# Block sums of the compressed cache computed in the projection stage, and the triangular sum of stick-breaking attention as two products of a split operand

## The edit

Two things are changed. The gathers and sums of the compressed cache move to the POOL program of the projection stage: each group is now gathered in four parts of 512 elements per partition, four groups before each of the first three tile copies and four after, with buffers in parts of `TT` and `OT` that this stage does not use yet; the sums go to memory and come back in the second stage. The page addresses are computed by DVE in the projection stage. And in the second stage the softplus is split into a rounded high part and the rest (`float32r` both), and the triangular sum is two `float32r` products instead of one `float32` product; the score banks are four instead of three, and ACT and PE use them one unit later.

```diff
-        arena = sb1("arena", [128, KD * NP1])
+        arena = sb1("arena", [128, (KD - 1) * NP1])
+        W1_last = tail.enter_context(nc.sbuf_tensor("W1_last", [128, NP1], F32))
...
+            load(idx_c, RO_d, pt_in)
+            for s in range(4):
+                load(idx_pt[s:128:4, :], I["page_table"].rearrange("b j -> j b"), pt_in)
...
+            def cmp_gather(g):
+                if g >= 2:
+                    pool.wait_ge(cmp_half, 5 * (g - 1))
+                for q in range(4):
+                    G.indirect_dma_start(cmp_set[g % 2][:, q, :], None, cmp_caches[g % 2],
+                                         bass.IndirectOffsetOnAxis(ap=idx_cmp.bitcast(U32)[:, 4 * (g // 2) + q:4 * (g // 2) + q + 1], axis=0))\
+                     .then_inc(cmp_in[g % 2], 16)
+
+            def cmp_sum(g):
+                x = cmp_set[g % 2]
+                pool.wait_ge(cmp_in[g % 2], 64 * (g // 2 + 1))
+                at = 512 + 64 * (g % 8)
+                for n, (dst, a, b) in enumerate(((x[:, 0:2, :], x[:, 0:2, :], x[:, 2:4, :]), (x[:, 0, :], x[:, 0, :], x[:, 1, :]),
+                                                 (x[:, 0, 0:256], x[:, 0, 0:256], x[:, 0, 256:512]),
+                                                 (x[:, 0, 0:128], x[:, 0, 0:128], x[:, 0, 128:256]),
+                                                 (TT[:, 7 - g // 8, at:at + 64], x[:, 0, 0:64], x[:, 0, 64:128]))):
+                    G.tensor_tensor(dst, a, b, ALU.add).then_inc(cmp_half, 1)
+                    pool.wait_ge(cmp_half, 5 * g + n + 1)
+
+            pool.wait_ge(idx_ready, 1)
+            pool.wait_ge(kv_done, 2)
+            pool.wait_ge(xn_ready, 3)
+            cmp_gather(0)
+            cmp_gather(1)
+            for part in range(4):
+                if part:
+                    tile(part - 1)
+                for g in range(4 * part, 4 * part + 4):
+                    cmp_sum(g)
+                    if g + 2 < 2 * NB:
+                        cmp_gather(g + 2)
+            for a in range(2):
+                pool.dma_start(sums_d[:, a, :], TT[:, 7 - a, 512:1024]).then_inc(sums_out, 16)
+            pool.wait_ge(sums_out, 32)
+            with pool.Fori(3, NT) as i:
                 tile(i)
...
+            dve.wait_ge(pt_in, 80)
+            chain(V.tensor_scalar(idxf, idx_pt, 32.0, None, ALU.mult))
...
+            for b in range(NB):
+                last = V.tensor_scalar(idx_cmp[:, 4 * b:4 * b + 4], idx_c[:, 9:13], idxf[:, b:b + 1], None, ALU.add)
+            last.then_inc(idx_ready, 1)
...
-        zbank = lambda u: bank((0, 1, 5)[u % 3])
+        zbank = lambda u: bank((0, 1, 4, 5)[u % 4])
...
                     pe.wait_ge(S2["bdA"], t + 1)
-                    if x >= 3:
-                        pe.wait_ge(S2["a_ready"], x - 2)
+                    if x >= 4:
+                        pe.wait_ge(S2["a_ready"], x - 3)
...
-                    last = MM(zbank(v), K("negtri"), spu[v % 2], start=False, stop=True, skip_group_check=True)
+                    for part in (sp_hi, sp_lo):
+                        last = MM(zbank(v), negtri_r, part[v % 2], start=False, stop=(part is sp_lo), skip_group_check=True)
...
-                        act.wait_ge(S2["spA_ready"], u - 1)
+                        act.wait_ge(S2["R_ready"], u - 1)
                     chain(A(buf, z, ACT.Abs))
...
-                v = u - 1
+                v = u - 2
                 if 0 <= v < len(units):
                     act.wait_ge(S2["tri_done"], v + 1)
...
                     dve.wait_ge(S2["l_ready"], u + 1)
+                    chain(V.scalar_tensor_tensor(zab[u % 2], zbank(u), 0.0, zab[u % 2], ALU.max, ALU.add))
                     if u >= 2:
                         dve.wait_ge(S2["tri_done"], u - 1)
-                    V.scalar_tensor_tensor(spu[u % 2], zbank(u), 0.0, zab[u % 2], ALU.max, ALU.add)\
-                        .then_inc(S2["spA_ready"], 1)
-                    dve.wait_ge(S2["spA_ready"], u + 1)
+                    chain(V.tensor_copy(sp_hi[u % 2], zab[u % 2]))
+                    V.tensor_tensor(sp_lo[u % 2], zab[u % 2], sp_hi[u % 2].bitcast(F32), ALU.subtract).then_inc(S2["spA_ready"], 1)
```

More of the change, by code:

```diff
@@ L146, in row_offsets @@
     p = np.arange(128)[:, None]
-    return np.ascontiguousarray(np.concatenate([(p % 4) * 8 + np.arange(8)[None], p % 4], 1).astype(np.int32))
+    return np.ascontiguousarray(np.concatenate([(p % 4) * 8 + np.arange(8)[None], p % 4, (p % 4) * 4 + np.arange(4)[None]], 1).astype(np.int32))
 class Chain:
@@ L200, in build @@
         xm_d = nc.dram_tensor("normed_rows", [NCOL, D], F32).ap()
+        sums_d = nc.dram_tensor("block_sums", [128, 2, 512], F32).ap()
         slots_d = nc.dram_tensor("slot_rows", [NSLOT * 128, D], F32).ap()
@@ L228, in build @@
         idx_all = sb("page_rows", [128, 9 * NB], I32)
+        idx_cmp = sb("page_parts", [128, 4 * NB], I32)
         small = sb("small", [128, SMALL])
@@ L241, in build @@
         NGt = sb1("NGt", [128, NT, 12])
-        arena = sb1("arena", [128, KD * NP1])
-        W1 = arena[:, :].rearrange("p (j n) -> p j n", j=KD)
+        arena = sb1("arena", [128, (KD - 1) * NP1])
+        tail = first_stages.enter_context(ExitStack())
+        W1_last = tail.enter_context(nc.sbuf_tensor("W1_last", [128, NP1], F32))
+        W1_first = arena[:, :].rearrange("p (j n) -> p j n", j=KD - 1)
+        W1 = lambda j, at, w: W1_first[:, j, at:at + w] if j < KD - 1 else W1_last[:, at:at + w]
         wmem = TT[:, 0:4, :].rearrange("p a b -> p (a b)").rearrange("p (j n) -> p j n", j=KD)
@@ L322, in build @@
         first_in = [sem(f"first_in{n}") for n in range(3)]
+        pt_in, idx_ready, cmp_half, sums_out = (sem(n) for n in ("pages_in", "rows_ready", "sum_step", "sums_out"))
+        cmp_in = [sem(f"part_in{n}") for n in range(2)]
+        cmp_caches = [I[n][0].rearrange("n (s r) d -> (n s) (r d)", r=8) for n in ("cache_nsa_cmp_k", "cache_nsa_cmp_v")]
+        cmp_set = [TT[:, 0:4, 512:1024], OT[:, 4:8, 512:1024]]
+        idxf = OT[:, 7, 256:256 + NB]
+        idx_pt = OT[:, 7, 264:264 + NB].bitcast(I32)
+        idx_c = OT[:, 7, 272:272 + 13].bitcast(I32)
         w_chunk_in = [sem(f"w_chunk_in{n}") for n in range(5)]
@@ L358, in _ @@
             for c in range(NCH):
-                load(W1[:, :, c * CH:c * CH + CH], W1_d[:, :, c * CH:c * CH + CH], w_chunk_in[c])
+                load(W1_first[:, :, c * CH:c * CH + CH], W1_d[:, 0:KD - 1, c * CH:c * CH + CH], w_chunk_in[c])
+                load(W1_last[:, c * CH:c * CH + CH], W1_d[:, KD - 1, c * CH:c * CH + CH], w_chunk_in[c])
+            load(idx_c, RO_d, pt_in)
+            for s in range(4):
+                load(idx_pt[s:128:4, :], I["page_table"].rearrange("b j -> j b"), pt_in)
             sp_e.wait_ge(xn_ready, 1)
@@ L447, in _ @@
             pool.wait_ge(pool_done, 1)
-            with pool.Fori(0, NT) as i:
+            G = nc.gpsimd
+            def cmp_gather(g):
[31 more added lines that the diff above has]
+            with pool.Fori(3, NT) as i:
                 tile(i)
@@ L644, in _ @@
             mem_keys(1)
+            dve.wait_ge(pt_in, 80)
+            chain(V.tensor_scalar(idxf, idx_pt, 32.0, None, ALU.mult))
+            for b in range(NB):
+                last = V.tensor_scalar(idx_all[:, 9 * b:9 * b + 8], idx_c[:, 0:8], idxf[:, b:b + 1], None, ALU.add)
+            chain(last)
+            chain(V.tensor_scalar(idxf, idx_pt, 4.0, None, ALU.mult))
+            for b in range(NB):
+                last = V.tensor_scalar(idx_all[:, 9 * b + 8:9 * b + 9], idx_c[:, 8:9], idxf[:, b:b + 1], None, ALU.add)
+            chain(last)
+            chain(V.tensor_scalar(idxf, idx_pt, 16.0, None, ALU.mult))
+            for b in range(NB):
+                last = V.tensor_scalar(idx_cmp[:, 4 * b:4 * b + 4], idx_c[:, 9:13], idxf[:, b:b + 1], None, ALU.add)
+            last.then_inc(idx_ready, 1)
             def normed(i, R):
@@ L820, in project @@
                     for j in range(4 * (h % 2), 4 * (h % 2) + 4):
-                        last = MM(bank(PBANK[c])[0:R, 0:CH], hTs[:, j, 0:R], W1[:, j, c * CH:(c + 1) * CH],
+                        last = MM(bank(PBANK[c])[0:R, 0:CH], hTs[:, j, 0:R], W1(j, c * CH, CH),
                                   start=(j == 0), stop=(j == KD - 1))
@@ L827, in project_sample @@
                 pe.wait_ge(hts_ready, 3)
-                pe.wait_ge(w_chunk_in[c], 16)
+                pe.wait_ge(w_chunk_in[c], 32)
                 if c >= 3:
@@ L833, in project_sample @@
                         at = c * CH + s * (CH // 2)
-                        last = MM(bank(PBANK[c])[64 * s:64 * s + NB, 0:CH // 2], hTs[:, j, 0:NB], W1[:, j, at:at + CH // 2],
+                        last = MM(bank(PBANK[c])[64 * s:64 * s + NB, 0:CH // 2], hTs[:, j, 0:NB], W1(j, at, CH // 2),
                                   start=(j == 0), stop=(j == KD - 1), skip_group_check=True)
@@ L951, in build @@
         stage_over()
+        tail.close()
```

(41 more changed lines are left out.)

## The computation

```python
def stick_breaking(q, k, v, q_pos, k_pos):
    z = jnp.einsum('bqhd,bkhd->bhqk', q, k).astype(jnp.float32) * (q.shape[-1] ** -0.5)
    past = k_pos[None, :] < q_pos[:, None]
    log_keep = jnp.where(past, jax.nn.log_sigmoid(-z), 0.0)
    after = lax.cumsum(log_keep, axis=3, reverse=True) - log_keep
    a = jnp.where(past, jnp.exp(jax.nn.log_sigmoid(z) + after), 0.0)
    return jnp.einsum('bhqk,bkhd->bqhd', a.astype(v.dtype), v)

def compress_blocks(rows, pe, phi):
    return jnp.einsum('bnd,de->bne', jnp.mean(to_blocks(rows, CMP_BLOCK) + pe, axis=2), phi)

# layer_sample:
    gather = lambda c: c[page_table].reshape((b, past) + c.shape[2:])
    kc_all = jnp.concatenate([gather(c_ck), bi['kc']], axis=1)
    vc_all = jnp.concatenate([gather(c_cv), bi['vc']], axis=1)
    kcmp = rmsnorm(compress_blocks(kc_all, lp['nsa_pe_k'], lp['nsa_phi_k']), lp['nsa_kn_g'][0])
    vcmp = compress_blocks(vc_all, lp['nsa_pe_v'], lp['nsa_phi_v'])
```

## The kernel as it stood

| what | value |
|---|---|
| time, median of 3 runs | 2193.3 us (2185.49 to 2194.99) |
| profiled execution: its time / its span | 2188.89 us / 2187.1 us |
| mean granted TensorE clock | 0.934 |
| busy share PE / PEld / DVE / ACT / POOL | 88% / 61% / 39% / 25% / 20% |

### Profiler output for the unedited kernel

One profiled execution on the slowest core, in us unless ns is written; L12 is line 12 of the kernel. 1 busy time (PEld: TensorE's weight loads), 2 busy tenths in 40 slices (PEclk: granted clock), 3 DMA queues, 4 the chain that ended last, 5 costly groups with the idle time before them and its releaser, 6 DMA issues. The chain is left out here.

```text
span 2187.1 us, 26022 instructions
## 1 busy us (share of the span) xinstructions
PE 1929.6 (88%) x9870; PEld 1336.4 (61%) x9870; DVE 847.9 (39%) x1452; ACT 550.5 (25%) x1177; POOL 442.9 (20%) x536
## 2 busy tenths in 40 slices
PE   5899999967998996858999998999999579999991
PEld 2355555544656775337988787878544367777770
DVE  1433333332356665746666565522111511111114
ACT  2122322224565553522122121211000001111110
POOL 0000000002263440101133332311000043333313
PEclk9999999977998998988999999999999689999996
DMA  8110110002122112826455555534211099998116
GB/s 301 37 42 26 33 46 26 17 13 59 39 77 74 63 59 110 279 93 212 145 195 190 195 196 184 181 113 143 85 57 58 11 369 402 360 360 315 45 49 251
DMA packets 140998, 301.35 MB, mean 138 GB/s; under 512 B 28439, under 2 KB 92608, under 8 KB 127401
## 3 DMA queue, kind: packets, MB, share of 16 engines
q0 software_dynamic: 43840, 197.23, 24.4%
q1 hardware_dynamic: 97066, 102.85, 14.8%
HBM read 294.88 MB, written 36.59 MB: 152 GB/s over the span
## 5 line engine op out<-in xcount | busy, mean ns | idle before, releaser
L821 PE MATMUL PS<-arena,OT 128*128 128x492 f32 x640 | 280.0, 585 | 7.5 <-ACT small L506 7.5
L2095 PE MATMUL PS<-rows_high,gate_high 128*128 128x344 f32 x768 | 263.1, 343 | 15.6 <-DVE rows_low L2217 15.6
L2097 PE MATMUL PS<-rows_high,gate_low 128*128 128x344 f32 x768 | 249.4, 325 | 0.0
L2096 PE MATMUL PS<-rows_low,gate_high 128*128 128x344 f32 x768 | 249.4, 325 | 0.0
L821 PEld LDWEIGHTS PS<-arena,OT 128*128 128x128 f32 x640 | 118.9, 192 | 133.0 <-issue 120.9
L2095 PEld LDWEIGHTS PS<-rows_high,gate_high 128*128 128x128 f32 x768 | 148.5, 193 | 45.2 <-issue 39.1
L2096 PEld LDWEIGHTS PS<-rows_low,gate_high 128*128 128x128 f32 x768 | 148.1, 193 | 2.0
L2097 PEld LDWEIGHTS PS<-rows_high,gate_low 128*128 128x128 f32 x768 | 148.0, 193 | 0.0
L2766 DVE TENSOR_TENSOR small<-small,PS 128x256 f32<-128x256 f32 x32 | 13.5, 421 | 300.7 <-ACT small L2724 300.7
L2143 ACT ACTIVATE small<-PS 128x344 f32<-128x344 f32 x96 | 43.9, 457 | 337.3 <-PE PS L2101 337.3
L2036 POOL DMA_INDIRECT TT<-in_cache_sb_k,page_rows x64 | 61.4, 959 | 325.5 <-DVE TT L2188 278.2
(11 more groups left out here) (526 smaller groups left out, 3148.1 us busy)
## 6 DMA issues: line engine op xcount, KB each, us to landing
gate<-in_w_in SPq DMA_DIRECT2D x32, 512.0 KB, 5.8
slot_rows<-small SPq DMA_DIRECT2D x32, 512.0 KB, 3.5
arena<-in_w_in SPq DMA_DIRECT2D x5, 1968.0 KB, 19.2
OT<-in_x_prompt SPq DMA_DIRECT2D x8, 512.0 KB, 4.7
hT_scratch<-OT SPq DMA_DIRECT2D x8, 512.0 KB, 3.8
small<-in_w_branch SPq DMA_DIRECT2D x32, 128.0 KB, 7.4
arena_last<-in_x_prompt SPq DMA_DIRECT2D x8, 512.0 KB
normed_rows<-arena_last SPq DMA_DIRECT2D x8, 512.0 KB, 2.7
```

The lines of the kernel that those rows point to most:

```text
L821: last = MM(bank(PBANK[c])[0:R, 0:CH], hTs[:, j, 0:R], W1[:, j, c * CH:(c + 1) * CH], start=(j == 0), stop=(j == KD - 1))
L2095: MM(G, H[:, k, :], hTh[:, k, cols], start=(k == 0), stop=False)
L2096: MM(G, H[:, k, :], hTl[:, k, cols], start=False, stop=False)
L2097: MM(G, L[:, k, :], hTh[:, k, cols], start=False, stop=(k == KD - 1))
```

## Forecast, written ahead of the run

PE was taken to set the pace in the 36 stick-breaking units, at 3.60 us each. The terms 14 + 6 + 3 - 3 = 20 us gave 2173 us, expected between 2158 and 2187 us.

## Timing with the edit

Run time went down by 1.0%.

The kernel after takes 2173.0 us (median of 6 runs, 2161.1 to 2174.0) against 2193.2 us; the ratio is 0.9899 with a 95% interval from 0.9877 to 0.9921, so it is about 1% faster. The profiled execution has a span of 2171.6 us, 15.5 us less than that of before.

What follows compares the result with a forecast made beforehand.

Steps and rivals of the forecast that it cites:

- the split: Triangular sum in stick-breaking: two split products take 0.46 us against 0.86 us, about 0.4 us a unit, 14 us in all.
- DVE's copy and subtraction: Stick-breaking units: some 1.1 us more DVE work per unit, staying under the new pace of about 3.2 us.
- The banks: Stick-breaking score banks: the fourth takes the longer chain off the scores' wait; no gain of its own was counted.
- The start of the second stage: Without DVE's page-table wait and address work there, the first triangular product could start some 6 us sooner.
- Late queries: Second stage: POOL no longer makes a tile's queries late between its sums, about 3 us gained.
- The projection stage: Receives 16 sums and 64 gathers on POOL; slower DVE operations beside them may cost 3 us.
- four groups of POOL's work fit into a tile: Projection stage: four groups, some 45 to 50 us, fit into one tile of about 51 us.

## Looking back

### Why the total came out as predicted, and two of its terms did not

The forecast of 2173 us met the measured 2173.0 us, but part of that is luck: the cost in the projection stage was set five to seven times too low, and gains that the forecast did not count made up for it.

- **The main cause of the gain** is PE's work in the 36 units of stick-breaking (a unit is one tile of queries and one block of keys). A unit went from 3.60 us to 2.97 us. With the four banks and the later order alone, and one float32 product, it took 3.37 us, so the split product is worth 0.40 us a unit, 36 x 0.40 = 14 us, and the kernel without it took 2185.3 us, ratio 0.9968 against 0.9899 with it. The prediction had priced the split at 0.4 us a unit, scaling the spacing of such products in a later stage by their columns to 0.23 us each, and that held: the second of the two starts 0.23 us ahead of the next float32 product, and the four scores and the pair together take 1.43 us where the scores and one float32 product take 1.83 us. PE waited for DVE's copy and subtraction 0.2 us once in all units.
- **The banks were priced at nothing.** The prediction used the fourth bank only to say that the longer chain would not hurt. By the trace's pitch the banks and the later order take away PE's wait for ACT before the scores, 0.23 us a unit, 36 x 0.23 = 8 us. The times with and without them, both with one float32 product, do not separate that from noise (ratios 0.9968 and 0.9982).
- **The start of the second stage** was priced at 6 us. From the stage's first instruction to the first triangular product it took 16.4 us before and takes 10.7 us now: 5.7 us. The page table and the addresses no longer stand there.
- **Late queries** (POOL preparing a tile's queries too late, because it was adding) were priced at 3 us. Behind the start of the units the trace of before shows 1.5 us of PE idle for POOL, and that of after none; the term was too large.
- **The projection stage** was priced at 3 us for slower DVE operations and cost 16 to 22 us in three profiles with the same code in that stage (519.5 and twice 525.5 us against 503.3 us). This is the step that failed. That four groups of POOL's work fit into a tile held, but closely: with a tile's copies they took 49.7 us (130.34 to 180.05 us), the tiles of before are 47.6 to 48.0 us and not the 51 us that the prediction took, and it was beside tiles stretched to 52.5 us and more that POOL waited 2.7 us or longer for ACT before every tile copy. What was not weighed is where DVE's slowed operations stand: on the chain of each tile that PE waits for. With the four wide additions of each group left out and all gathers kept, the stage took 505.1 us, each tile 48 us, and the whole kernel 2151.2 us, ratio 0.9830. So the wide additions are the cost; in the tile that was looked at they give two waits of PE, of 1.65 and 1.45 us, that the kernel before does not have, and behind them a block of eight products granted the lower clock (1.2 and not 2.4 GHz) for 6.8 us, which took 6.47 us and not 3.57 us.
- **The second half of the second stage**, 64 jobs of sparse attention, was not in the sum at all and gained 11.2 us (183.6 to 172.4 us). It is the same effect seen from the other side: in the kernel before, POOL's additions stretched DVE operations there. The kernel before without the wide additions took 172.0 us in that half, and 2180.2 us in all.

POOL's additions hold up DVE only in some operations. Four products with both inputs in SBUF went from 0.28 us to 1.23 us each on the mean: the two that ran beside the issue of a gather still took 0.28 us, the two beside additions 3.05 and 1.33 us. A one-input operation on 256 elements (0.28 us alone, where a two-input one of that size takes 0.42 us) went to 2.44 us. A reduction of 1024 elements from PSUM took 1.225 us in both kernels, a product with one input in PSUM 0.69 us beside an addition as without one, and the reciprocal 1.754 us in both. The groups by line of the kernel after for the second tile:

```profile
L772 DVE TENSOR_TENSOR small<-small 32x128 f32<-32x128 f32 x4 | 4.9, 1233 | 1.0 <-ACT small L600 1.0
L759 DVE TENSOR_SCALAR small<-small 128x256 f32<-128x256 f32 x1 | 2.4, 2436 | 0.0
...
L760 DVE RECIPROCAL small<-small 128x256 f32<-128x256 f32 x1 | 1.8, 1754 | 0.0
...
L826 DVE TENSOR_REDUCE small<-PS 128x4 f32<-128x1024 f32 x1 | 1.2, 1225 | 6.5 <-PE PS L960 6.5
```

The Trainium skill, on its page "SBUF — State Buffer", section "Who interferes with whom", says that such DVE operations (two SBUF inputs, or a double-port mode) share a port pair with GpSimd as an exclusive lock, that the second to come waits for the whole instruction of the first, and that reductions are free of it. The trace agrees in which operations are held up, and in the waiting: an operation with both inputs in SBUF (128x256, 0.49 us in the kernel before) that began at 211.77 us took 1.90 us and ended 0.3 us after an addition of POOL (211.01 to 213.37 us). Who came first cannot be told from recorded starts: the third of the four products began at 199.42 us, 0.54 us ahead of POOL's addition, and ended 0.16 us after it.

The sum by profiles is then +22 in the projection stage, -21 in the units and -11 in the sparse attention, or -10 us, and the rest of the program was 5.8 us shorter. That rest took between 1327 and 1335 us in six profiled executions, 1335 us in the run with the moved sums alone, so this last part is not laid to the change. The terms of the units add up to more than the 21 us: 14 for the split, 8 for the banks, 6 for the start and 1.5 for the queries, some 29 us. The rest went to the clock. These are the third and the fourth eighth of the units' stretch (views by windows, two rows of before, then two of after):

```profile
544.60:565.30 20.70, 20.70 (x136) 15.03 (x135) 4.15 (x6) 10.51 (x21) 1.77 (x2) 0.99 0.00 1
565.30:586.00 20.70, 20.51 (x114) 13.87 (x114) 6.17 (x13) 9.39 (x17) 2.73 (x3) 0.92 0.00 0
```

```profile
561.60:579.70 18.10, 18.10 (x88) 13.26 (x87) 6.44 (x14) 5.80 (x13) 1.69 (x2) 0.69 0.00 1
579.70:597.80 18.10, 18.10 (x91) 13.06 (x92) 6.77 (x14) 7.74 (x13) 0.00 (x0) 0.72 0.00 0
```

By an estimate, the share short of full clock times the length, 1.9 us were lost there before and 10.7 us after, 9 us more. It is not the changed units alone: the kernel before without the wide additions, with the same PE program there as the kernel before, was granted 0.75 and 0.76. What sets the clock there is left open. Without this difference of the clock the terms give 14 + 8 + 6 + 1.5 + 11 less 16 to 22, some 18 to 25 us, and the medians differ by 20 us.

### What to carry to other kernels

Work moved to an idle engine is not free when its operations hold up those of another engine on the critical chain: look at which operations of the other engine stand beside it, by their operands, and who waits for them, and count the clock that PE loses behind each new wait. Here the same additions cost 11 us in the stage that they left and 16 to 22 us in the stage that they went to; a place beside DVE operations that the trace shows unhindered (reductions, the reciprocal, products with one input in PSUM) would be the one to look for, which no run here tried. And when a total agrees with a forecast, compare the stages before believing the terms.

### What the runs showed of the hardware that was not expected

The cost of the split products went by columns from one stage to another: 0.155 us apart at 344 columns, 0.23 us at 512. But where a float32 product hands over to a split one, the recorded starts seem to mislead by some 0.2 us: the first split product is recorded 0.03 us after a score product that costs 0.22 us, and lasts 0.58 us where the second lasts 0.40 us. A price is safer read from a distance that ends on both sides at products of one kind, here 1.83 us against 1.43 us.

In the part of the units that also holds many products of 4 columns, PE counts as busy all the time, yet the granted clock there was 0.99 in the kernel before, 0.69 in the kernel after and 0.75 in the kernel before without wide additions.
